# Attention in a hybrid block: on TensorE a step's projections move ahead of the next step's score products

## The diff under test

In the loop over steps, the units of step x are issued to TensorE before the score products of step x+1 instead of after them. The products, their number, and the programs of the other engines stay as they are.

```diff
@@ pe_attention, for x in range(C.NS):
         h, i, g, ti, first, last = C.step(x)
         w = C.blocks[g]
         gb = C.gb_of[x]
+        for u in C.units_at[x]:
+            pe_unit(C, pe, take, u)
         if x + 1 < C.NS:
             pe_qk(C, pe, take, x + 1)
-        for u in C.units_at[x]:
-            pe_unit(C, pe, take, u)
         if h == 15:
             for kg, dt, eg in C.early_at.get(i, ()):
                 pe_a(C, pe, take, 0, kg, dt, eg)
```

## The program it belongs to

```python
xn = rmsnorm(x, g_in)
proj = jnp.einsum('bsd,de->bse', xn, w_in)
gB, gC, h, z_conv, c_q, c_kv, k_rope, z_attn = jnp.split(proj, PROJ_SPLITS, axis=-1)
y_conv = gB * causal_short_conv(gC * h, conv_w) * jax.nn.silu(z_conv)
q  = einsum(rmsnorm(c_q), w_uq)      # 16 heads x (128 + 64 rotary)
kv = einsum(rmsnorm(c_kv), w_ukv)    # 16 heads x (128 key + 128 value)
# rotary on q_pe and on the shared key part; scores over 192 dims
attn = softmax(mask(q_full @ k_full.T * ATTN_SCALE)) @ v    # key chunk <= query chunk, chunks of 64
y = concat([y_conv, attn * silu(z_attn)])
out = rmsnorm(x + y @ w_out, g_final)
```

## The kernel as it stood

| | before |
|---|---|
| time, median of three runs | 2558.77 us |
| span of the profiled execution, slowest core (7, place 3) | 2567.2 us |
| spans of all cores | 2538.5 to 2567.2 us |
| granted TensorE clock, mean of core 7 | 0.994 |
| TensorE matmul busy | 2508.8 us, 98% |
| VectorE busy | 1449.6 us, 56% |
| ScalarE busy | 986.3 us, 38% |

### One profiled run, no edit

How to read it: one execution, slowest core, us unless ns; L and a number is a source line. 1 busy time by engine, 2 the same in 40 slices (tenths; PEclk the granted TensorE clock), 3 DMA queues, 4 the chain that set the end, 5 groups by cost and what they waited for, 6 DMA issues and landing times.

```text
span 2567.2 us, 42190 instructions; the slowest of 8 cores (2538.5 to 2567.2 us)
## 1 busy us (share of the span) xinstructions
PE 2508.8 (98%) x14960; PEld 1354.8 (53%) x14960; DVE 1449.6 (56%) x2245; ACT 986.3 (38%) x1676; POOL 86.0 (3%) x162
## 2 busy tenths in 40 slices
PE   8989999999999999999999999999999999999998
PEld 4545555555455555555556555555555554445443
DVE  4557856566564656456535676667766677211414
ACT  8941000000001655201017667766677676100112
POOL 1000000000000111000000000100100000000000
PEclk9989999999999999999999999999999999999999
DMA  9936667677675678365655633643324002567996
GB/s 228 263 94 198 201 196 211 209 217 212 180 225 132 113 134 133 99 179 182 185 137 93 78 58 58 90 64 62 61 55 75 9 1 88 185 202 205 292 371 205
DMA packets 135024, 383.99 MB, mean 150 GB/s; under 512 B 14496, under 2 KB 37152, under 8 KB 134688
## 3 DMA queue, kind: packets, MB, share of 16 engines
q1 hardware_dynamic: 108416, 297.75, 38.1%
q0 software_dynamic: 24672, 80.37, 19.6%
q10 hardware_dynamic: 1728, 3.15, 0.3%
HBM read 444.21 MB, written 50.92 MB: 193 GB/s over the span
## 4 chain that ended last, share of the span: by engine, by line
PE 81%; DMA 8%; DVE 6%; issue 3%; ACT 2%; SPq 0%; ACTq 0%; DVEq 0%; POOLq 0%
PE ps L618 80%; DMA stg_d<-w_in_t 5%; DVE ws_d L1227 1%; DMA wst_d<-w_ckv 1%; ACT uw_d L996 1%; DVE ACC_d L1227 1%; DMA ust<-w_in_t 1%; DMA ust_d<-w_in_t 1%; DMA XG<-x_own 1%; DVE CC_d L1384 1%; DVE HB_d L1227 0%; ACT HB_d L1208 0%; PE ps L751 0%; DVE QN_d L1227 0%; DVE TQ_d L1227 0%
## 5 line engine op out<-in xcount | busy, mean ns | idle before, releaser
L618 PE MATMUL ps<-XG,ws_d 128*128 128x384 bf16 (+2 forms) x4864 | 878.7, 343 | 12.5 <-DVE ws_d L1227 12.5
L618 PEld LDWEIGHTS ps<-XG,ws_d 128*128 128x128 bf16 x4864 | 475.5, 98 | 412.3 <-issue 19.0
L1227 DVE TENSOR_TENSOR ACC_d<-ACC_d,PT_d 128x768 f32<-128x768 f32 (+4 forms) x496 | 459.3, 931 | 134.3 <-ACT PT_d L1159 111.2
L1227 DVE TENSOR_TENSOR ws_d<-stg_d,g_in 128x1024 bf16<-128x1024 f32 x304 | 360.8, 1219 | 207.2 <-DMA stg_d<-w_in_t 207.0
L1159 ACT ACTIVATE PT_d<-ps 128x928 bf16<-128x928 f32 (+1 forms) x448 | 388.8, 872 | 188.5 <-PE ps L618 153.6
L618 PE MATMUL ps<-QN_d,KH_d 128*128 128x384 bf16 (+3 forms) x976 | 325.4, 335 | 0.0
L618 PE MATMUL ps<-TQ_d,K_d 128*128 128x384 bf16 (+3 forms) x976 | 323.8, 335 | 0.0
L618 PE MATMUL ps<-PT_d,VH_d 128*128 128x384 bf16 (+3 forms) x976 | 248.2, 334 | 10.1 <-ACT PT_d L1159 1.3
L618 PE MATMUL ps<-WC_d,xb_d 128*128 128x512 bf16 (+1 forms) x1664 | 210.8, 286 | 0.0
L618 PE MATMUL ps<-XG,uw_d 128*128 128x384 bf16 (+1 forms) x768 | 145.3, 350 | 8.3 <-ACT uw_d L996 3.8
L618 PEld LDWEIGHTS ps<-WC_d,xb_d 128*128 128x128 bf16 x1664 | 105.3, 98 | 89.8
(11 more groups left out here) (150 smaller groups left out, 1995.8 us busy)
## 6 DMA issues: line engine op xcount, KB each, us to landing
stg_d<-w_in_t SPq DMA_DIRECT2D x304, 512.0 KB, 5.4
WO_d<-wbf SPq DMA_DIRECT2D x128, 512.0 KB, 5.6
wbf<-w_out_t POOLq DMA_DIRECT2D x64, 512.0 KB, 13.4
xb_d<-x_tile POOLq DMA_DIRECT2D x52, 512.0 KB, 7.7
ust<-w_in_t SPq DMA_DIRECT2D x20, 512.0 KB, 15.9
wst_d<-w_ckv SPq DMA_DIRECT2D x16, 576.0 KB, 5.5
ust_d<-w_in_t SPq DMA_DIRECT2D x16, 512.0 KB, 16.4
WQ_d<-w_uq_t POOLq DMA_DIRECT2D x16, 512.0 KB, 5.2
```

Source lines behind the costliest of these rows:

```text
L618: return pe.e.matmul(o, l, r, start=start, stop=stop, skip_group_check=True)
L1227: return dve.e.tensor_tensor(out=o, in0=a, in1=b, op=op)
```

## A guess before measuring

TensorE was taken to set core 7's pace in attention, except for waits in steps without a unit. Losses of 1.4 us a head, by 16 heads 22 us, on 2558 us; it named 2578 us, range 2556 to 2606 us.

## On the chip

Change in run time: +1.0%.

The changed kernel takes 2590.18 us (median; 2560.89 us for the kernel before, measured beside it): ratio 1.0104, 95% interval 1.0078 to 1.013. One of the four executions of either kernel was disturbed (2800.7 and 2854.82 us); the medians are of all four, the ratio leaves these two out. The profiled execution took 2589.31 us.

What follows compares the result with a forecast made beforehand.

Steps and rivals of the forecast that it cites:

- The window: In attention, the unit of step x-1 leaves the window between step x's scores and the value product needing their exponential.
- Nothing to win: In attention steps without a unit, TensorE's 0.22 us waits at every other step stay; at most 18 us if all went.
- The edge to the steps without a unit: After the last unit of a block's first steps, exponential, inverse and next exponential queue up: 0.7 us more waiting.
- The masked steps: Masked steps of attention on core 7 may lose some 0.3 us.
- The key unit beside the other inverse: In the 384-column block a key unit's emptying (0.596 us) and the other inverse share one step: 0.4 us lost.
- The other places: Cores of other places have 13 to 29 us in hand; their short masked steps may lose more than core 7's.
- The sum: The losses in attention on core 7 together: 1.4 us a head, by 16 heads 22 us.

## Looking back

### Why the prediction was right on the whole, and wrong on the largest term

The forecast was a loss of some 20 us, to 2578 us within 2556 to 2606 us; measured were 2590.18 us against 2560.89 us, ratio 1.0104 (1.0078 to 1.013). Direction, kind and range held. That the total came so near owes something to luck: over half of the loss came from a wait that the forecast did not know.

**The main cause.** With a unit (a projection's products, used as filler) ahead of the next scores, those scores' exponential starts one unit later on ScalarE, and what is queued behind it slips too. That costs nothing where TensorE has another unit to run in the meantime, and about 2 us a head in three places where it has not. The largest, 1.12 us in each head, is a unit that waits for its PSUM bank to be emptied. With the next scores put first again in these three places alone, and 13 of 20 units left in the changed order, the kernel ran at 1.0015 (1.0 to 1.003) of the time before, and a head of the slowest core took 53.03 us, against 54.94 us with the whole change and 52.86 us before.

**The window.** The step that a unit leaves the window between a step's scores and its value product was right: the profile after shows ScalarE idle 1.80 us while a unit runs, where an exponential used to start 0.32 us into the unit.

**Nothing to win.** It was said that the 0.22 us waits at every other step without a unit would stay. They did: the distances between value products are 1.17 and 1.40 us after the change as before. One small reading was off: the exponential that was said to release a waiting product (1737.74 us, before) belongs to the product of 1738.83 us, which came 1.18 us after the one before it and did not wait.

**The edge to the steps without a unit.** Forecast 0.7 us a head, because exponential, inverse and exponential queue up behind the scores. The mechanism was right and the size somewhat large: with the changed order at the last units only, the kernel before lost 0.47 us a head, and with the old order put back there the changed kernel won 0.50. The sum behind the forecast (2.35 + 0.94 + 0.15 us on ScalarE against 2.6 us on TensorE) gives 0.84 us and not 0.7, and no row shows its 2.35 us; after the change, the next exponential started 1.85 us behind the first (1742.35 to 1744.20 us). It was also not so that the inverse used to run while TensorE still had the unit to do: before, it began at 1735.32 us, when the unit of 1733.32 us (1.73 us) had ended. What ran beside the unit was the exponential.

**The masked steps.** Forecast 0.3 us; the gap ahead of one masked step's value product grew by 3.5 us in ten heads, 0.35 each. The chain was not foreseen: the late exponential of one masked step delays VectorE's mask, then an addition of 1.12 us and a query's emptying of 0.55 us stand ahead of the next step's mask in the same queue. With the scores first again at the later of the two units involved, the gap stayed at 0.67 us; at both, it was back at 0.32.

**The key unit beside the other inverse.** This is the term that failed: 0.4 us a head was forecast, from a unit's emptying and an inverse sharing a step of ScalarE. Measured were 1.12 us in each head, over half of the loss. What was overlooked is a matter of banks, not of ScalarE's load. Units and the sum over partitions use two banks in turn; the sum's turn puts two successive units into one bank. The second unit then waits for a chain: first unit, scores, 0.81 us exponential, 0.59 us emptying, while TensorE has little more than a value product of about 0.3 us. Before, the exponential started 0.32 us behind the start of the first unit instead of 1.83 us, and TensorE had the next scores (0.65 us) to do ahead of the second unit. With scores first at these two steps of a head, a head took 53.78 us instead of 54.94 and TensorE waited for no emptying and no inverse at all in attention. Emptying units one step sooner instead won nothing (1.0109, 1.0091 to 1.0128): the wait moved to the next unit, which needs the bank in which the sum waits for its inverse, and kept its size (1.16 us). So my first reading after the result, that the one-step delay of the emptying was to blame, fell as well.

TensorE did not step around such a wait. While the unit waited (it began at 1436.60 us), the scores of the next step, which need no bank of the ring and whose own banks an exponential had left at about 1434.1 us, started only at 1437.46 us, behind it. The Trainium skill, in "TensorE: Matmul & The Clock Gate" under "The mechanism", says that matmuls start and end strictly in program order; this trace agrees.

**The other places.** It was left open whether their short masked steps would lose more than they had in hand. They lost 2.25 us a head (place 2) and 1.41 us (place 0), and place 3 still ended last. The ring is at work there too: the waits for an emptying on cores 6 and 4 (16.3 and 15.6 us, none before) were gone with scores first at the two unit steps behind a block's end. The rest of their loss was not taken apart; with scores first at all three places a head took 45.31 and 23.90 us there, against 45.29 and 24.17 before.

**The sum.** 1.4 us a head was forecast, 2.085 measured; the ring accounts for the difference (1.12 in place of 0.4). Against it stand 0.2 us less at the edge; 0.05 more at the masked step and 0.10 at the sum over partitions make up most of the rest. Times 16 heads the forecast's own terms give 22 us, which is 2581 us and not the 2578 that it names; attention of the slowest core grew by 30.3 us.

### What to carry to other kernels

When filler work moved ahead of the work that feeds another engine, the cost here did not lie in the steps full of filler but at their ends. In another kernel, look for steps without filler, for masks in another queue, and for buffers whose turn a rare operation takes. A ring of two buffers that also serves a sum breaks its rhythm when the sum takes its turn, and whoever comes next can wait for the whole chain that frees it; emptying one of its users sooner may only hand the wait to the next, as it did here. Filler behind the feeding work hid these chains; if it must go in front, keep the old order in the two or three steps around each break.
